# Up projection of a float32 feed-forward block: the sums of the weights on GpSimd instead of VectorE

## The chip, the cores and the metric

The kernel runs on one core of a Trainium2 chip. The metric is the device time of one execution in microseconds (us); lower is better. Engines are named as in the profile: PE is TensorE, DVE is VectorE, ACT is ScalarE, POOL is GpSimd (called Pool in the code), SP is SyncE.

## The reference

The program computes two transformer blocks on 512 tokens of width 1024 in float32. The part in question is the up projection of the first block's feed-forward layer. With `h` of 512 x 1024 and `w_up` of 1024 x 5632:

```python
def conv_ffn(h, w_up, dw_w, dw_b, w_down, b_down):
    u = dwconv(h @ w_up, dw_w, dw_b)        # depthwise, 3 taps along the tokens
    g, val = jnp.split(u, 2, axis=-1)       # 2816 columns each
    return (jax.nn.silu(g) * val) @ w_down + b_down
```

Beside it the kernel computes a matrix-vector product that the second block needs (`silu(c_2) @ ada_w_2`, 1024 x 6144, "modulation" below).

## The kernel before

Phases follow one another, each a block of instruction lists, one per engine. In `phase_ffn_up` the up projection runs over NF = 22 "pairs": pair n is one tile of 128 gate columns and 128 value columns of `w_up`, one 1 MB tile, double buffered in the two slots of `K.ws`. A pair's product is computed in Winograd's form of Strassen's scheme: tokens and inner dimension are each cut in two, and seven products of four matmuls (a 128 x 128 block of weights on 256 tokens) take the place of eight. The profile records each float32 matmul as two, so that a full pair has 56 records. The scheme needs four sums of blocks of the weights ahead of four of the products: `mix_weights` makes them, four element-wise operations of 128 x 512 each, one of them in place in the tile, the others in the free end of the same slot.

TensorE's order in pair n: products p13 and p2 (for n >= 2; those of pairs 0 and 1 are made in the phase before), p4, then a wait for the four sums and for a copy by ScalarE, then p7 (its end, `raw_mm`, lets SyncE load the tile of pair n + 2 into this slot), p6 (`sixth_mm`), p5, and the last product (`third_mm`). Behind pairs 4 to 15 stand the modulation's matmuls (`ada_products`) for one tile of `ada_w_2`. The two waits in question are

```python
                product(pe, p4, w[:, KH:KD, P:2 * P], t4)
                pe.wait_ge(K.w_mixed.sem, 4 * n + 4)
                pe.wait_ge(first_out.sem, n + 1)
```

VectorE's order in step n: `join_second`, `join_third`, `join_last` of pair n - 1 (they wait for `third_mm` and add PSUM to rows in SBUF), `side_taps` (four scalar_tensor_tensor of 128 x 511, after two `seeds` of ScalarE), `mix_weights` of pair n + 1, one small sum for the modulation, in every second step two products `gate_value`, then `join_first` of pair n. ScalarE's order in step n: the two `seeds` of pair n - 1 (L1158, after `join_last`), the copy `first_copy` (L1151) of pair n for which TensorE waits, the modulation's copy, and in every second step two silu.

GpSimd's queue in this phase: it issues the first two tiles of `ada_w_2` (2 MB each, L1241) and the modulation's bias, broadcast over the partitions (2 MB, L1245); then four rows, each broadcast to 512 KB (L225: one from `gate_rows`, three from `rows`), and waits until all four have landed (L1250). Then comes a loop over n that waits for `third_mm` of pair n, makes one operation of 128 x 1024 on the rows or on the residual (L1256 to L1266, twelve in all, needed in the next phase only), and from n = 5 on issues the next tile of `ada_w_2` into the buffer whose products are done.

The sums of pair 0 are made by VectorE in the phase before (L1038), ahead of and after the change.

Of the kernel before, what the change touches and what calls it, by code (L numbers as in the profile page):

```python
# [9 lines left out]
ALU = mybir.AluOpType  # L10
# [7 lines left out]
NT = T // P  # L18
# [10 lines left out]
NF = D_FF // P  # L29
# [42 lines left out]
def link(engine, instruction, signal):  # L72

    engine.wait_ge(signal.sem, signal.by(instruction))
# [100 lines left out]
def col(K, name, i=0, n=1):  # L175
    return K.cols[:, COLS[name] + i:COLS[name] + i + n]
# [749 lines left out]
def up_tile(K, at):  # L926

    slot = K.ws[:, at % 2, :]
    w = slot[:, 0:KD * 2 * P].rearrange("p (k m) -> p k m", k=KD)
    sums = slot[:, KD * 2 * P:KD * 2 * P + 3 * KH * P].rearrange("p (s k m) -> p s k m", s=3, k=KH)  # L930
    return w, sums


def mix_weights(K, dve, at, summed):

    dve.wait_ge(K.ws_landed[at % 2].sem, 16 * (at // 2 + 1))
    w, sums = up_tile(K, at)
    a11, a12, a21, a22 = w[:, 0:KH, 0:P], w[:, KH:KD, 0:P], w[:, 0:KH, P:2 * P], w[:, KH:KD, P:2 * P]
    link(dve, dve.tensor_tensor(sums[:, 0], a21, a22, ALU.add), summed)
    summed.by(dve.tensor_tensor(sums[:, 1], sums[:, 0], a11, ALU.subtract))  # L940
    link(dve, dve.tensor_tensor(a21, a11, a21, ALU.subtract), summed)
    summed.by(dve.tensor_tensor(sums[:, 2], a12, sums[:, 1], ALU.subtract))
# [21 lines left out]
def join_first(dve, K, n, rows):  # L964

    first = rows[:, 1, HI].unsqueeze(1).to_broadcast([P, 2, EARLY])
    return dve.tensor_tensor(rows[:, :, LO], first, quarter_pair(K, n, 0), ALU.add)


def join_second(dve, K, n, rows):  # L970

    shared = rows[:, 1, LO].unsqueeze(1).to_broadcast([P, 2, EARLY])
    return dve.tensor_tensor(rows[:, :, HI], shared, quarter_pair(K, n, 3), ALU.add)


def join_third(dve, K, n, rows):

    shared = rows[:, 1, HI].unsqueeze(1).to_broadcast([P, 2, EARLY])
    return dve.tensor_tensor(rows[:, 1, :].rearrange("p (a t) -> p a t", a=2), shared, quarter_pair(K, n, 2), ALU.add)  # L979


def join_last(dve, K, n, rows):

    return dve.tensor_tensor(rows[:, 0, HI], rows[:, 0, HI], quarters(K, n)[5], ALU.add)
# [81 lines left out]
def phase_ffn_up(nc, K, ctx):  # L1066
# [7 lines left out]
    raw_mm, sixth_mm, third_mm = sig("up_tile_used"), sig("up_sixth_summed"), sig("up_third_summed")  # L1074
    first_out, join1, join2, join3, join4 = (sig(n) for n in ("up_first_out", "up_c11", "up_u3_u4", "up_c2", "up_c12"))
    at = K.ws_taken
    rows = lambda n: K.hmid[:, n + 1:n + 3, :]
    late = FIRST + ADA_TILES
# [6 lines left out]
    with nc.Block() as block:  # L1085
# [97 lines left out]
        @block.vector  # L1183
        def _(dve):
            def gate_value(n):
                dve.wait_ge(gated.sem, n + 1)
                done.by(dve.tensor_tensor(K.hmid[:, n, :], conv(n)[0], conv(n)[1], ALU.mult))

            def side_taps(n):
                for order, half in enumerate((1, 0)):  # L1190
                    dve.wait_ge(seed.sem, 2 * n + order + 1)
                    c, u = conv(n)[half], rows(n)[:, half, :]
                    for to, fr, tap in ((slice(1, T), slice(0, T - 1), 0), (slice(0, T - 1), slice(1, T), 2)):
                        link(dve, dve.scalar_tensor_tensor(out=c[:, to], in0=u[:, fr], scalar=taps[:, n, 4 * half + tap:4 * half + tap + 1], in1=c[:, to],  # L1194
                                                           op0=ALU.mult, op1=ALU.add), conved)

            def columns(j):
                if j == 3:
                    dve.wait_ge(a2cols.sem, 4)
                    link(dve, dve.tensor_tensor(K.fold[:, 3, :], col_bank[:, 0:KD, 0], col(K, "ada_b_2", 0, KD), ALU.add), K.dve_step)  # L1200
                    link(dve, dve.tensor_tensor(K.fold[:, 2, :], col_bank[:, KD:2 * KD, 0], col(K, "ada_b_2", KD, KD), ALU.add), K.dve_step)
                    link(dve, dve.tensor_scalar(K.fold[:, 2, :], K.fold[:, 2, :], 1.0, None, ALU.add), K.dve_step)
                    link(dve, dve.tensor_tensor(K.fold[:, 2, :], K.fold[:, 2, :], col(K, "norm1_g_2", 0, KD), ALU.mult), a2out)

            def modulation(j):
                if j == 4:
                    dve.wait_ge(a2bias.sem, 16)
                if 4 <= j < ADA_TILES:
                    dve.wait_ge(a2rows.sem, j - 3)
                    row = K.arow[:, (j - 4) // 2, 512 * (j % 2):512 * (j % 2) + 512]  # L1210
                    link(dve, dve.tensor_tensor(row, row, K.bank[7], ALU.add), a2out)

            for n in range(NF + 1):
                if n:
                    dve.wait_ge(third_mm.sem, n)
                    link(dve, join_second(dve, K, n - 1, rows(n - 1)), join2)
                    join3.by(join_third(dve, K, n - 1, rows(n - 1)))
                    join4.by(join_last(dve, K, n - 1, rows(n - 1)))
                    side_taps(n - 1)
                if n + 1 < NF:  # L1220
                    mix_weights(K, dve, at + n + 1, K.w_mixed)
                columns(n - 1 - FIRST - 1)
                modulation(n - 1 - FIRST - 1)
                if n == late + 2:
                    dve.wait_ge(n2in.sem, 16)
                    link(dve, dve.tensor_scalar(K.arow[:, 2, :], K.arow[:, 2, :], 1.0, None, ALU.add), K.dve_step)
                    link(dve, dve.tensor_tensor(K.arow[:, 2, :], K.arow[:, 2, :], aw[:, 0, 0:D], ALU.mult), K.dve_step)
                if n and (n - 1) % 2:
                    gate_value(n - 2)
                    gate_value(n - 1)  # L1230
                if n < NF:
                    dve.wait_ge(first_out.sem, n + 1)
                    dve.wait_ge(sixth_mm.sem, n + 1)
                    link(dve, join_first(dve, K, n, rows(n)), join1)

        @block.gpsimd
        def _(pool):
            def ada(j):
                if j >= 2:
                    pool.wait_ge(a2mm.sem, j - 1)  # L1240
                a2in[j % 2].by(pool.dma_start(aw[:, j % 2, :], d["ada_w_2"][j]), 16)  # L1241

            ada(0)
            ada(1)
            a2bias.by(pool.dma_start(K.arow[:, :, :].rearrange("p a n -> p (a n)"), d["ada_b_2"].rearrange("a b n -> (a b n)")[2 * D:6 * D].partition_broadcast(P)), 16)  # L1245
            pool.wait_ge(K.gates_out.sem, 16)
            spread(K, pool, 0, d["gate_rows"][0, KD:2 * KD, :].rearrange("k p -> (k p)"))
            for slot, name in ((1, "b_down"), (2, "ln1_g"), (3, "ln1_b")):
                spread(K, pool, slot, d["rows"][ROWS.index(name)])
            pool.wait_ge(K.rows_landed.sem, K.rows_landed.n)  # L1250
            r = [K.row[:, i, :] for i in range(4)]
            x = [K.res[:, t, :] for t in range(NT)]
            for n in range(late):
                pool.wait_ge(third_mm.sem, n + 1)
                if n == 0:
                    link(pool, pool.tensor_tensor(r[1], r[0], r[1], ALU.mult), K.pool_step)  # L1256
                if n == 1:
                    link(pool, pool.tensor_scalar(r[3], r[3], ALPHA, 0.0, ALU.mult, ALU.add), K.pool_step)
                if n == 2:
                    link(pool, pool.tensor_tensor(r[3], r[3], r[1], ALU.add), K.pool_step)  # L1260
                if n == 3:
                    link(pool, pool.tensor_scalar(r[2], r[2], ALPHA, 0.0, ALU.mult, ALU.add), K.pool_step)
                if 4 <= n < 4 + NT:
                    link(pool, pool.tensor_tensor(x[n - 4], x[n - 4], r[2], ALU.mult), K.pool_step)
                if 4 + NT <= n < 4 + 2 * NT:
                    link(pool, pool.tensor_tensor(x[n - 4 - NT], x[n - 4 - NT], r[3], ALU.add), K.pool_step)  # L1266
                if 2 <= n - FIRST + 1 < ADA_TILES:
                    ada(n - FIRST + 1)
            pool.wait_ge(a2mm.sem, ADA_TILES)
            n2in.by(pool.dma_start(aw[:, 0, 0:D], d["norm2_g"].partition_broadcast(P)), 16)  # L1270
    K.memory.release("h_mixed0", "h_mixed1", "h_mixed2", "ffn_value", "ffn_taps", "ada2_stage", "ada_part", "ada_vec", "ada_vec2", "ada_sel", "ada_sel_rows")


# [1892 lines left out]
```

## Time and profile before

| | |
|---|---|
| median of 3 runs | 2381.17 us (2379.39 to 2381.99) |
| the profiled execution | 2377.38 us, span 2375.5 us |
| PE busy | 2179.5 us, 92% |
| DVE busy | 1284.1 us, 54% |
| POOL busy | 398.3 us, 17% |
| `phase_ffn_up` | 432 us to 740 us of the span |

A busy share is an average over phases with different limits. In a timeline each line is one run of equal instructions of an engine, with its start, its duration, and in brackets the idle time ahead of it and what ended that. Times are microseconds from the span's start.

### The profile page before, as it was taken

To read this page: it belongs to the slowest core of one execution; us is meant where nothing else is said; L and a number is where in the kernel's file an instruction comes from. 1 tells how busy PE (TensorE), PEld (TensorE's weight loads), DVE (VectorE), ACT (ScalarE), POOL (GpSimd) and SP (SyncE) were. 2 spreads that over 40 slices of the span, in tenths; PEclk is the share of its full clock that TensorE was granted. 3 is DMA by queue.
4 is the path that set the end of the run, shared out by engine and by line. 5 is a ranking of instruction groups with operands and counts; after the bars stand their busy time and mean duration, and the time that the engine had idled before them with its cause. 6 is when DMAs were issued, how large, how long until landed. Compare 5 with 4: busy or idle time off the path is not lost. (4 is left out here: it accounts for less than half of the span.)

```text
span 2375.5 us, 26957 instructions
## 1 busy us (share of the span) xinstructions
PE 2179.5 (92%) x10107; PEld 1197.1 (50%) x10107; DVE 1284.1 (54%) x2415; ACT 464.0 (20%) x916; POOL 398.3 (17%) x771
## 2 busy tenths in 40 slices
PE   6998989999999999999878899898699999999976
PEld 3444554777785455443344598545333333333332
DVE  3446862766671130002987433434876667767756
ACT  2012561121110021002325323101001111111121
POOL 0005000111000000000000000000244444444424
PEclk9999999999999999999989999998899999999998
DMA  9412100545524016952102100401299999899877
GB/s 384 184 74 80 36 1 20 230 146 209 212 80 177 36 71 251 386 231 89 38 7 105 58 2 2 177 36 54 80 385 381 424 365 409 345 416 395 366 281 297
DMA packets 68994, 446.54 MB, mean 188 GB/s; under 512 B 12275, under 2 KB 12931, under 8 KB 44065
## 3 DMA queue, kind: packets, MB, share of 16 engines
q0 software_dynamic: 36176, 254.42, 26.8%
q1 hardware_dynamic: 32722, 190.78, 20.8%
q8 instruction: 68, 1.11, 0.2%
q14 instruction: 28, 0.23, 0.0%
HBM read 416.27 MB, written 73.45 MB: 206 GB/s over the span
## 5 line engine op out<-in xcount | busy, mean ns | idle before, releaser
L2789 PE MATMUL psum<-arena 128*64 128x512 f32 (+1 forms) x1088 | 368.3, 606 | 38.1 <-DVE arena L2837 16.3
L2837 DVE STREAM_TRANSPOSE arena<-arena 32x256 f32<-32x256 f32 x832 | 362.1, 435 | 15.5 <-DMA arena<-scratch_h,arena 3.8
L960 PE MATMUL psum<-arena 128*128 128x256 f32 x1232 | 271.3, 381 | 2.0 <-PEq L999 1.9
L2789 PEld LDWEIGHTS psum<-arena 128*64 128x64 f32 (+1 forms) x1088 | 144.5, 166 | 227.0 <-issue 202.6
L960 PEld LDWEIGHTS psum<-arena 128*128 128x128 f32 x1232 | 233.9, 191 | 45.0 <-issue 13.8
L2780 PE MATMUL psum<-arena 128*64 128x512 f32 (+1 forms) x544 | 186.2, 599 | 1.1 <-ACT arena L2815 1.1
L1061 PE MATMUL psum<-arena 128*128 128x512 f32 x352 | 151.8, 592 | 0.3 <-PEq L1085 0.3
L2780 PEld LDWEIGHTS psum<-arena 128*64 128x64 f32 (+1 forms) x544 | 68.5, 163 | 113.1 <-issue 111.8
L868 PE MATMUL psum<-arena 128*128 128x512 f32 x256 | 111.3, 593 | 2.3 <-DVE arena L2397 1.5
L1416 PE MATMUL psum<-arena 128*128 128x512 f32 x256 | 110.0, 592 | 0.0
L1061 PEld LDWEIGHTS psum<-arena 128*128 128x128 f32 x352 | 66.7, 190 | 83.4 <-issue 83.3
L2843 DVE COPY arena<-psum 128x512 f32<-128x512 f32 x51 | 35.3, 691 | 132.5 <-PE psum L2780 132.5
L420 DVE SCALAR_TENSOR_TENSOR arena<-arena 128x512 f32<-128x512 f32 x120 | 94.8, 833 | 11.7 <-PEq L456 10.4
L2811 ACT ACTIVATE arena<-psum 128x256 f32<-128x256 f32 x51 | 19.6, 383 | 379.3 <-PE psum L2789 379.3
L1489 DVE COPY arena<-psum 128x512 f32 x12 | 8.3, 691 | 149.7 <-PE psum L1416 104.3
L1565 PE MATMUL psum<-arena 128*128 128x512 f32 x128 | 67.0, 654 | 14.6 <-ACT arena L1665 12.6
L1416 PEld LDWEIGHTS psum<-arena 128*128 128x128 f32 x256 | 48.7, 190 | 61.2 <-issue 61.2
L868 PEld LDWEIGHTS psum<-arena 128*128 128x128 f32 x256 | 48.1, 190 | 61.3 <-issue 59.0
L1194 DVE SCALAR_TENSOR_TENSOR arena<-arena 128x511 f32<-128x511 f32 x88 | 69.0, 784 | 15.7 <-ACT arena L1158 13.4
L1158 ACT ACTIVATE arena<-arena 128x512 f32<-128x512 f32 x44 | 33.5, 807 | 215.9 <-DVE arena L979 215.9
L2887 POOL DMA_INDIRECT arena<-in_exp_down,arena x68 | 69.2, 1018 | 34.2 <-issue 34.2
L2887 POOL DMA_INDIRECT arena<-in_exp_gu,arena x68 | 69.2, 1017 | 32.4 <-issue 32.4
(522 smaller groups left out, 3041.4 us busy)
## 6 DMA issues: line engine op xcount, KB each, us to landing
scratch_expert_out<-arena SPq DMA_DIRECT2D x18, 2048.0 KB, 18.3
scratch_expert_out<-arena SPq DMA_DIRECT2D x51, 512.0 KB, 9.1
arena<-in_w_ada SPq DMA_DIRECT2D x12, 2048.0 KB, 17.0
arena<-in_ada_w POOLq DMA_DIRECT2D x12, 2048.0 KB, 8.1
arena<-in_w_up SPq DMA_DIRECT2D x22, 1024.0 KB, 4.8
arena<-in_w_in SPq DMA_DIRECT2D x9, 2048.0 KB, 8.9
arena<-in_w_down SPq DMA_DIRECT2D x5, 2048.0 KB, 7.7
arena<-in_w_o SPq DMA_DIRECT2D x2, 2048.0 KB, 8.3
```

The costliest lines, as they stand in the source:

```text
L420: K.tap.by(dve.scalar_tensor_tensor(out=conv[:, k, :], in0=x, scalar=w, in1=conv[:, k, :], op0=ALU.mult, op1=ALU.add))
L868: last = pe.matmul(K.bank[2 * t + half], lhs[:, k, P * t:P * t + P], row(k)[:, 512 * half:512 * half + 512], start=(k == 0), stop=(k == pe ...
L960: last = pe.matmul(out, w[:, k, :], x[:, k, :], start=(k == 0), stop=(k == KH - 1))
L1061: out = pe.matmul(K.bank[2 * t + half], K.hmid[:, k, P * t:P * t + P], w[:, k % 4, 512 * half:512 * half + 512], start=(first and k == inn ...
L1194: link(dve, dve.scalar_tensor_tensor(out=c[:, to], in0=u[:, fr], scalar=taps[:, n, 4 * half + tap:4 * half + tap + 1], in1=c[:, to], op0=A ...
L1416: last = pe.matmul(K.bank[4 * s + b], w[:, k, P * b:P * b + P], K.h[:, k, :], start=(k == 0), stop=(k == KD - 1))
L1565: last = pe.matmul(K.bank[6 if m == 0 else 7], K.gw[:, m % 2, P * k:P * k + P], K.h[:, k, :], start=(k == 0), stop=(k == KD - 1))
L2780: last = pe.matmul(K.bank[5 + half][r, :], ht[:, b, P * k + r.start:P * k + r.stop], down[:, lane, D * k + 512 * half:D * k + 512 * half + ...
L2789: last = pe.matmul(K.bank[2 + s][r, :], xt[:, s, P * k + r.start:P * k + r.stop], gu[:, lane, 2 * E_FF * k:2 * E_FF * (k + 1)], start=(k = ...
L2837: last = dve.transpose(channels[c:c + 32, :, a:a + 32], tokens[a:a + 32, :, c:c + 32])
L2843: dve.tensor_copy(out[:, (s - 1) % U, 512:D], K.bank[6]).then_inc(out_dve.sem, 1)
L2887: pool.indirect_dma_start(to[:, lane, :], None, src, offset, bounds_check=EXPERTS * P - 1, oob_is_err=False).then_inc(landed_[lane].sem, 16)
```

## The change

`mix_weights` of pairs 1 to 21 leaves VectorE's list and goes into GpSimd's. That of pair 1 stands behind the issue of the bias and ahead of the four row loads. The others stand in the loop behind the wait for the four rows: the loop now waits for `third_mm` of pair n - 1, makes the sums of pair n + 1, and then does the row operation. The row operations start with n = 1 instead of 0. The wait for the rows is written twice, which changes nothing. The loads of `ada_w_2` keep their n, whose wait is now one pair earlier. After the loop come the load of `norm2_g` and the sums of pairs 17 to 21.

```diff
@@ VectorE, step n
                     side_taps(n - 1)
-                if n + 1 < NF:
-                    mix_weights(K, dve, at + n + 1, K.w_mixed)
                 columns(n - 1 - FIRST - 1)
@@ GpSimd
             a2bias.by(pool.dma_start(...))
+            mix_weights(K, pool, at + 1, K.w_mixed)
             pool.wait_ge(K.gates_out.sem, 16)
             spread(K, pool, 0, d["gate_rows"][0, KD:2 * KD, :].rearrange("k p -> (k p)"))
             for slot, name in ((1, "b_down"), (2, "ln1_g"), (3, "ln1_b")):
...
             pool.wait_ge(K.rows_landed.sem, K.rows_landed.n)
...
-            for n in range(late):
-                pool.wait_ge(third_mm.sem, n + 1)
-                if n == 0:
+            pool.wait_ge(K.rows_landed.sem, K.rows_landed.n)
+            for n in range(1, late):
+                pool.wait_ge(third_mm.sem, n)
+                mix_weights(K, pool, at + n + 1, K.w_mixed)
+                if n == 1:
                     link(pool, pool.tensor_tensor(r[1], r[0], r[1], ALU.mult), K.pool_step)
...
                 if 2 <= n - FIRST + 1 < ADA_TILES:
                     ada(n - FIRST + 1)
             pool.wait_ge(a2mm.sem, ADA_TILES)
             n2in.by(pool.dma_start(aw[:, 0, 0:D], d["norm2_g"].partition_broadcast(P)), 16)
+            for n in range(late, NF - 1):
+                pool.wait_ge(third_mm.sem, n)
+                mix_weights(K, pool, at + n + 1, K.w_mixed)
```

## Rows read from the trace of the kernel before

**Rows 1.** The page, part 1: busy time, share of the span, instructions.
```profile
PE 2179.5 (92%) x10107; PEld 1197.1 (50%) x10107; DVE 1284.1 (54%) x2415; ACT 464.0 (20%) x916; POOL 398.3 (17%) x771
```
**Rows 2.** Stretches: length, busy PE, PEld, DVE, ACT, POOL, granted clock, DMA share, GB/s.
```profile
449.70:462.00 12.30, 12.20 (x57) 10.43 (x57) 10.80 (x17) 4.33 (x6) 0.00 (x0) 1.00 0.98 398
...
486.00:726.00 240.00, 240.00 (x1193) 192.45 (x1193) 151.65 (x230) 46.17 (x79) 25.16 (x19) 1.00 0.45 165
```
**Rows 3.** Timeline of TensorE, the phase's start.
```profile
431.96 54.11 PE L960 MATMUL psum<-arena 128*128 128x256 f32 x248 [1.95 <-PEq L999]
```
**Rows 4.** Timeline of VectorE: second joins, and the sums of pair 2.
```profile
440.94 0.69 DVE L973 TENSOR_TENSOR arena<-arena,psum 128x512 f32<-128x512 f32 x1 [2.77 <-PE psum L960]
...
448.00 0.69 DVE L939 TENSOR_TENSOR arena<-arena 128x512 f32<-128x512 f32 x1 [1.60 <-DMA arena<-in_w_up]
...
462.00 0.69 DVE L973 TENSOR_TENSOR arena<-arena,psum 128x512 f32<-128x512 f32 x1 [0.64 <-PE psum L960]
...
474.09 0.69 DVE L973 TENSOR_TENSOR arena<-arena,psum 128x512 f32<-128x512 f32 x1 [0.35 <-PE psum L960]
...
515.24 0.69 DVE L973 TENSOR_TENSOR arena<-arena,psum 128x512 f32<-128x512 f32 x1 [2.77 <-PE psum L960]
...
530.16 0.69 DVE L973 TENSOR_TENSOR arena<-arena,psum 128x512 f32<-128x512 f32 x1 [2.77 <-PE psum L960]
```
**Rows 5.** Timeline of GpSimd.
```profile
433.37 0.55 POOL L1245 DMA_DIRECT2D arena<-in_ada_b  x1
433.88 0.55 POOL L225 DMA_DIRECT2D arena<-scratch_gate_rows  x1
434.40 1.59 POOL L225 DMA_DIRECT2D arena<-in_rows  x3
462.47 2.36 POOL L1256 TENSOR_TENSOR arena<-arena 128x1024 f32<-128x1024 f32 x1 [26.47 <-DMA arena<-in_rows]
464.93 1.35 POOL L1258 TENSOR_SCALAR arena<-arena 128x1024 f32<-128x1024 f32 x1
466.37 2.66 POOL L1260 TENSOR_TENSOR arena<-arena 128x1024 f32<-128x1024 f32 x1
...
515.23 2.37 POOL L1264 TENSOR_TENSOR arena<-arena 128x1024 f32<-128x1024 f32 x1 [11.60 <-PE psum L960]
```
**Rows 6.** L225 in 425:480, then in 210:230: time from issue to landing.
```profile
DMA to landing us min/median/max: 22.8/24.2/27.0
...
DMA to landing us min/median/max: 3.9/4.3/4.7
```
**Rows 7.** DMA issues: bias at 433.37, tile of `w_up` at 456.75; us to landing.
```profile
arena<-in_ada_b POOLq DMA_DIRECT2D x1, 2048.0 KB, 22.3
...
arena<-in_w_up SPq DMA_DIRECT2D x1, 1024.0 KB, 7.5
```
**Rows 8.** Groups of GpSimd: busy us, mean ns, idle before.
```profile
L1690 POOL TENSOR_TENSOR arena<-arena 128x256 f32<-128x256 f32 x16 | 9.8, 612 | 98.0 <-DVE arena L1737 98.0
```
**Rows 9.** TensorE after idle times, and granted clock of stretches behind them.
```profile
128.22 3.64 PE L244 MATMUL psum<-arena 128*32 128x512 f32 x16 [4.75 <-DMA arena<-in_w_ada]
198.87 7.11 PE L673 MATMUL psum<-arena 128*128 128x256 f32 x16 [7.15 <-PEq L456]
...
132.00:134.00 2.00, 2.00 (x3) 0.96 (x4) 0.00 (x0) 0.52 (x1) 0.00 (x0) 0.50 0.00 0
...
198.80:201.00 2.20, 2.13 (x5) 1.80 (x6) 2.13 (x4) 1.53 (x2) 2.17 (x1) 0.50 0.01 4
201.00:203.00 2.00, 2.00 (x4) 0.77 (x4) 2.00 (x4) 0.71 (x2) 1.93 (x2) 0.67 0.00 0
```
**Rows 10.** The side taps of VectorE: all 88 (ns min/median/max), and pair 2's four.
```profile
L1194 DVE SCALAR_TENSOR_TENSOR arena<-arena x88: 749/751/2726, 443.3 to 731.0; 128x511 f32<-128x511 f32 x88
...
464.29 6.07 DVE L1194 SCALAR_TENSOR_TENSOR arena<-arena 128x511 f32<-128x511 f32 x4 [0.55 <-ACT arena L1158]
```
**Rows 11.** Timeline of ScalarE: the copy of pair 4.
```profile
477.03 0.36 ACT L1151 ACTIVATE arena<-psum 128x256 f32<-128x256 f32 x1
```

More of the change, by code:

```diff
@@ L1252, in _ @@
             x = [K.res[:, t, :] for t in range(NT)]
-            for n in range(late):
-                pool.wait_ge(third_mm.sem, n + 1)
-                if n == 0:
+            pool.wait_ge(K.rows_landed.sem, K.rows_landed.n)
[3 more added lines that the diff above has]
+                if n == 1:
                     link(pool, pool.tensor_tensor(r[1], r[0], r[1], ALU.mult), K.pool_step)
-                if n == 1:
+                if n == 2:
                     link(pool, pool.tensor_scalar(r[3], r[3], ALPHA, 0.0, ALU.mult, ALU.add), K.pool_step)
-                if n == 2:
+                if n == 3:
                     link(pool, pool.tensor_tensor(r[3], r[3], r[1], ALU.add), K.pool_step)
-                if n == 3:
+                if n == 4:
                     link(pool, pool.tensor_scalar(r[2], r[2], ALPHA, 0.0, ALU.mult, ALU.add), K.pool_step)
[L1263 to L1266, printed above, removed]
+                if 5 <= n < 5 + NT:
+                    link(pool, pool.tensor_tensor(x[n - 5], x[n - 5], r[2], ALU.mult), K.pool_step)
+                if 5 + NT <= n < 5 + 2 * NT:
+                    link(pool, pool.tensor_tensor(x[n - 5 - NT], x[n - 5 - NT], r[3], ALU.add), K.pool_step)
                 if 2 <= n - FIRST + 1 < ADA_TILES:
```

## The prediction

> **What bounds the kernel now.** The page comes first, for the shares [rows 1]: TensorE is busy 92% of the span, VectorE 54%, GpSimd 17%. Those are averages, so the second view is the busy time by stretches of the phase. From 486 to 726 us TensorE is busy 240.00 of 240.00 us at full granted clock, VectorE 151.65; in pair 2 (449.70 to 462.00) TensorE lacks 0.10 us [rows 2]. The timeline of TensorE shows one run of 248 matmul records from 431.96 without a break [rows 3]. In this phase TensorE sets the end, and VectorE, which the change relieves, is ahead of it: on its timeline the second join starts when TensorE's last product ends, after an idle time [rows 4]. What is taken off VectorE can therefore give back 0.1 us, the one gap, and nothing else. The question becomes what the work does on its new engine, so the last views are GpSimd's timeline and its transfers [rows 5 to 7].
>
> From the second joins a clock of the phase can be made. They start some 0.2 us after the pair's last product. They stand at 440.94 for pair 0, 462.00 for pair 2 and 474.09 for pair 3 [rows 4]. So a pair takes 12.09 us, and one of its seven products 12.09 / 7 = 1.73 us. With the modulation behind it a pair takes 530.16 - 515.24 = 14.92 us. TensorE needs the four sums of a pair when p4 is done, that is four products before the pair's end: for pair 2 at 461.8 - 4 x 1.73 = 454.9 us.
>
> **Removed from VectorE.** Twenty-one times four operations of 0.69 us [rows 4], 2.8 us a pair. They lie beside a full TensorE, so this is worth nothing on the path. In the early pairs VectorE also no longer stands waiting for the tile of pair 2 until 448.00 [rows 4]; that too is off the path, but for the 0.1 us.
>
> **Price of the four sums on GpSimd.** The trace has no GpSimd tensor_tensor of 128 x 512. It has one of 256 elements at 612 ns [rows 8] and of 1024 at 2.37 us [rows 5]. On the line between them 512 elements cost 612 + 256 x (2370 - 612) / 768 = 1198 ns. Four are 4.8 us, with 0.1 us between linked operations (462.47 + 2.36 = 464.83, and the next starts at 464.93 [rows 5]) 5.1 us. Bounds: the operation can't cost less than 0.61 us (half its size) nor more than 2.37 us (twice its size), 2.7 to 9.8 us for four. Two of the operands are strided, and I keep the line's value.
>
> **Pair 1's sums.** They start when the bias is issued, at 433.9 [rows 5], and end at 439.0. TensorE wants them after p4 of pair 1, at 440.7 + 1.73 = 442.4. This costs nothing, with 3.4 us to spare. What is queued behind them on GpSimd are the four row loads, whose issue moves from 433.9 to 439.0, 5.1 us later.
>
> **Pair 2's sums: here the time goes.** They now stand behind GpSimd's wait for the four rows. Before, that wait covered 26.47 us of nothing urgent and ended at 462.47 [rows 5]; row operations had until the next phase. Now it holds up sums that TensorE needs at 454.9, so TensorE must stop. For how long depends on the landing. The rows landed 22.8 to 27.0 us after issue, while such a row alone took 3.9 to 4.7 [rows 6]: they stood in line. The bias issued ahead of them landed at 433.4 + 22.3 = 455.7 [rows 7], the first row at 433.9 + 22.8 = 456.7, the last at 462.5. The transfers ran at 0.98 of the DMA engines and 398 GB/s [rows 2]. A row that is issued at 439 to 441 still finds the bias ahead of it, so the later issue should cost nothing. One competitor goes: the tile of `w_up` asked for at 456.75 (1 MB, 7.5 us [rows 7]) is asked for after p7 of pair 2, which hasn't run. The four rows, 2.1 MB, at 398 GB/s take 5.3 us from 455.7, and are there at 461.0. Bounds for the landing: 461.0 below, 462.5 if nothing goes faster, 462.5 + 5.1 = 467.6 if they slip by the whole delay. I take 461.0.
>
> GpSimd then starts at 461.1, ends the sums at 466.2, and TensorE goes on at 466.4, 0.2 us for the signal as with the joins. Its stall beyond the old order is 466.4 - 454.9 = 11.5 us.
>
> **The clock after the stall.** In the stretches behind idle times of 4.75 and 7.15 us the granted clock was 0.50, that is 1.2 instead of 2.4 GHz [rows 9]. After 7.15 us of idle, TensorE resumed at 198.87, and the clock was 0.50 until 201.0 and 0.67 on average until 203.0: 2.13 + 1.33 = 3.5 us at half speed, 1.75 us lost. After 4.75 us it was still 0.50 up to 134.0, 5.8 us and 2.9 lost. I take 1.75, between 1 and 2.9.
>
> **Pair 3 and after.** GpSimd follows pair 2's sums with its first row operation (2.4) and pair 3's sums (5.1): 466.2 + 7.7 = 473.9. TensorE ends pair 2 at 466.4 + 6.9 + 1.75 = 475.1 and wants pair 3's sums at 480.3. Pair 4's sums run from about 475.4 to 480.5 and are wanted at 492.4. The stall comes once.
>
> In the steady part the sums of pair n + 1 start at the end of pair n - 1 and are wanted 12.1 + 5.2 = 17.3 us later (20.1 with the modulation). GpSimd needs 5.1, with a row operation 7.5: at least 9 us to spare. The last load, `norm2_g`, and its wait for the modulation's last product stand ahead of pair 17's sums, and take 3 us of that. The loads of `ada_w_2` go out some 10 us earlier in the cycle, at 7.7 us after a pair's end, beside a tile of `w_up`. If that tile lands as slowly as the one at 456.75, 7.5 us [rows 7], it comes at the moment GpSimd wants it or little later; the 9 us cover it.
>
> **VectorE beside GpSimd.** One of the four side taps of pair 2 took 2.73 us instead of 0.75, while GpSimd's tensor_tensor of 2.66 us ran from 466.37 [rows 5, 10]. Joins have one input in PSUM; the one at 515.24 kept its 0.69 us beside GpSimd's operation at 515.23 [rows 4, 5]. So side taps wait for GpSimd. At worst they run after all of its work: sums and row operation end 7.8 us after the pair's end, side taps 10.9, then one modulation sum (0.7), two gate products (1.4) and the first join (0.7) 13.7. That is under 14.92. Without row operation the side taps end at 8.4 of 12.09 us, as the sums did before. Only pairs 3 and 4 have row operations and 12.09 us: late by 1.0. What is late next is ScalarE's copy, done at 477.39 [rows 11], while TensorE wants it at 473.9 + 3 x 1.73 = 479.1. That slack of 1.7 us covers it. Cost nothing; with the slack gone, 1 us.
>
> **Sum.** 11.5 + 1.75 - 0 = 13.2 us. Against its own execution 2377.4 + 13.2 = 2390.6; that execution lay 3.8 us under the median of the runs, so the forecast is 2381.2 + 13.2 = 2394.4. No later phase hides it, since the phase ends on TensorE.
>
> **The rivals.**
>
> A, the forecast: one stall at pair 2, landing between 461.0 and 462.5, total 12 to 16 us. 2393 to 2397.5. Chance 0.74.
>
> B, the rows slip with their issue. Then they land at 467.6, the stall is 18.1 and the sum 19.8: 2401. For it: the delay is real; against it: the line ahead of them. Chance 0.13.
>
> C, the two engines hold each other off all along. The SBUF page of the Trainium skill ("SBUF — State Buffer", Who interferes with whom) says that a VectorE instruction with two SBUF inputs and a GpSimd one that reads SBUF exclude each other for their whole length; by that rule, the trace agrees (2.73 against 0.75 us). Whether it costs anything hangs on the operation's length. At 2.37 us each the sums take 9.8, with row operation 12.3, side taps, gate products and joins end at 18.2, against 14.92 + 1.7: 1.6 us a pair in eight pairs, 13 us. The first stall grows by 4.7, and pair 1's sums end at 443.7, 1.3 late. 2394.4 + 19 = 2413. Against it: 612 ns at 256. Chance 0.08.
>
> D, no stall, the other side: not slower. It needs the rows at 454.9 - 5.3 = 449.6 or sooner. If each were served as quickly as the early ones (4.7 us after issue [rows 6]), the last, issued at 440.6, would be there at 445.3, the change would cost nothing and give 0.1: 2381. Only if the queue served them ahead of 6 MB asked for earlier; the rows before show the opposite. Chance 0.05, a fifth of it a measured gain from run to run.
>
> **Range and chances.** A with the clock's bounds (1 or 2.9 instead of 1.75) and B give 2392 to 2401; with the scatter of the runs before (1.8 us below the median, 0.8 above) 2391.5 to 2402. The bound is 0.2%, 4.8 us, about what a measurement of this kernel can tell from no change. Slower: A, B, C, 0.95. Same 0.04, faster 0.01.
>
> **What the profile after would show.** TensorE idle once, some 11.5 us from 454.7 on, released by GpSimd's line 942. GpSimd's first row wait ending near 461 and pair 2's sums right behind, 1.2 us each. Granted clock 0.5 for some 3.5 us after. Later pairs at 12.1 and 14.9 us. VectorE's busy time down by 58 us less stretched side taps. The prediction is wrong if GpSimd's row wait ends at 449 or at 467, if the sums are far from 1.2 us, or if pairs from 5 on are longer than 14.92.

## The result and the profile after

The changed kernel took 2399.27 us in the median of four runs (2398.47 to 2401.77), the kernel before 2380.28 beside it (2379.01 to 2381.99): ratio 1.0074, 95% interval 1.006 to 1.0089. The forecast was 2394.4 with a range of 2391.5 to 2402. Direction and range held; 5 us of the 19 were not in the sum.

GpSimd's timeline after the change, the phase's start (start, duration, instruction, idle time ahead and its releaser):

```profile
433.38 0.55 POOL L1243 DMA_DIRECT2D arena<-in_ada_b  x1
433.93 1.29 POOL L939 TENSOR_TENSOR arena<-arena 128x512 f32<-128x512 f32 x1
...
437.87 1.27 POOL L942 TENSOR_TENSOR arena<-arena 128x512 f32<-128x512 f32 x1
439.08 0.58 POOL L225 DMA_DIRECT2D arena<-scratch_gate_rows  x1
439.65 1.57 POOL L225 DMA_DIRECT2D arena<-in_rows  x3
462.16 1.26 POOL L939 TENSOR_TENSOR arena<-arena 128x512 f32<-128x512 f32 x1 [20.94 <-DMA arena<-in_rows]
...
466.05 1.26 POOL L942 TENSOR_TENSOR arena<-arena 128x512 f32<-128x512 f32 x1
467.27 2.34 POOL L1257 TENSOR_TENSOR arena<-arena 128x1024 f32<-128x1024 f32 x1
```

The wait for the rows still ends at 462 (462.47 in [rows 5]), though the loads are issued 5.2 us later. Behind it now stand pair 2's sums, until 467.3. TensorE's timeline after the change answers to the unbroken run of [rows 3]:

```profile
431.98 22.69 PE L960 MATMUL psum<-arena 128*128 128x256 f32 x104 [1.97 <-PEq L999]
467.37 33.59 PE L960 MATMUL psum<-arena 128*128 128x256 f32 x144 [12.70 <-POOL arena L942]
...
502.74 12.35 PE L960 MATMUL psum<-arena 128*128 128x256 f32 x56
...
517.67 12.35 PE L960 MATMUL psum<-arena 128*128 128x256 f32 x56
```

There is one stop of 12.70 us, released by GpSimd's line 942, and then pairs of 14.93 us (502.74 to 517.67) as before (14.92). The stretches around the stop (length, busy PE, PEld, DVE, ACT, POOL, granted clock, DMA share, GB/s) show the clock:

```profile
454.70:458.00 3.30, 0.00 (x0) 0.00 (x0) 1.65 (x3) 0.70 (x2) 0.00 (x0) 1.00 1.02 369
458.00:460.00 2.00, 0.00 (x0) 0.00 (x0) 0.00 (x0) 0.00 (x0) 0.00 (x0) 0.57 0.75 289
460.00:467.30 7.30, 0.00 (x0) 0.00 (x0) 0.00 (x0) 0.00 (x0) 4.98 (x5) 0.50 0.02 8
467.37:470.00 2.63, 2.63 (x6) 2.18 (x7) 0.00 (x0) 0.00 (x0) 2.55 (x2) 0.50 0.00 0
470.00:472.00 2.00, 2.00 (x6) 1.55 (x6) 0.00 (x0) 0.00 (x0) 1.92 (x2) 0.51 0.00 0
472.00:474.00 2.00, 2.00 (x11) 1.77 (x10) 0.56 (x1) 0.00 (x0) 1.92 (x3) 1.00 0.81 270
486.00:725.00 239.00, 239.00 (x1189) 191.17 (x1188) 156.25 (x169) 47.90 (x81) 129.51 (x88) 1.00 0.43 164
```

TensorE resumes at 1.2 GHz and works at that level for 4.6 us, then at 2.4 GHz. From 486 on it is busy throughout, as in [rows 2]. The down projection starts at 740.90 instead of 726.01: 14.9 us. The span, however, is 24.4 us longer (2399.9 against 2375.5), so that 9.5 us must have come after this phase. Part of the experiments is about these.

### The profile page after: what moved, and what is told of

Read it like the earlier page. It is cut to its first block and busy times, and to the rows that moved or that the text cites. A ratio compares the mean times of both kernels' runs of the same rounds, so it can differ in the third digit from the quotient of the medians.

```text
span 2399.9 us, 26963 instructions
## 1 busy us (share of the span) xinstructions
PE 2191.9 (91%) x10107; PEld 1202.8 (50%) x10107; DVE 1274.7 (53%) x2331; ACT 465.0 (19%) x916; POOL 519.0 (22%) x855
## 5 line engine op out<-in xcount | busy, mean ns | idle before, releaser
L1061 PE MATMUL psum<-arena 128*128 128x512 f32 x352 | 151.8, 592 | 0.3 <-PEq L1085 0.3
L1194 DVE SCALAR_TENSOR_TENSOR arena<-arena 128x511 f32<-128x511 f32 x88 | 108.7, 1235 | 15.7 <-ACT arena L1158 13.4
L868 PE MATMUL psum<-arena 128*128 128x512 f32 x256 | 113.8, 604 | 2.3 <-DVE arena L2401 1.5
L1420 PE MATMUL psum<-arena 128*128 128x512 f32 x256 | 110.0, 592 | 0.0
L420 DVE SCALAR_TENSOR_TENSOR arena<-arena 128x512 f32<-128x512 f32 x120 | 91.2, 803 | 11.5 <-PEq L456 10.2
L1569 PE MATMUL psum<-arena 128*128 128x512 f32 x128 | 69.3, 673 | 13.6 <-ACT arena L1669 11.6
```

The costliest lines, as they stand in the source:

```text
L420: K.tap.by(dve.scalar_tensor_tensor(out=conv[:, k, :], in0=x, scalar=w, in1=conv[:, k, :], op0=ALU.mult, op1=ALU.add))
L868: last = pe.matmul(K.bank[2 * t + half], lhs[:, k, P * t:P * t + P], row(k)[:, 512 * half:512 * half + 512], start=(k == 0), stop=(k == pe ...
L1061: out = pe.matmul(K.bank[2 * t + half], K.hmid[:, k, P * t:P * t + P], w[:, k % 4, 512 * half:512 * half + 512], start=(first and k == inn ...
L1420: last = pe.matmul(K.bank[4 * s + b], w[:, k, P * b:P * b + P], K.h[:, k, :], start=(k == 0), stop=(k == KD - 1))
L1569: last = pe.matmul(K.bank[6 if m == 0 else 7], K.gw[:, m % 2, P * k:P * k + P], K.h[:, k, :], start=(k == 0), stop=(k == KD - 1))
```

## The experiments

Of each profile the table has four lengths: the up projection (TensorE's first product of the phase to the first down product), from there to the sparse attention's first matmul, the sparse attention to the first matmul of the phase behind it, and the rest of the span. The last column is not of the profiles: it is the ratio of the kernel's run times to those of the kernel before measured beside it, with its 95% interval. Times in the text are medians of such runs.

| kernel | up projection | next | sparse attention | rest | span | ratio to before |
|---|---|---|---|---|---|---|
| before, first profile | 294.05 | 380.7 | 159.8 | 1109.0 | 2375.5 | |
| before, second | 295.04 | 380.7 | 165.6 | 1112.8 | 2386.5 | 1.0005 (0.999 to 1.002) |
| before, third | 294.12 | 380.7 | 160.4 | 1113.1 | 2381.2 | 1.0004 (0.9989 to 1.0019) |
| changed, first profile | 308.92 | 380.7 | 165.8 | 1112.5 | 2399.9 | 1.0074 (1.006 to 1.0089) |
| changed, second | 308.67 | 380.7 | 166.0 | 1113.0 | 2402.7 | 1.0077 (1.0055 to 1.0099) |
| changed, third | 309.22 | 380.7 | 165.7 | 1112.4 | 2401.3 | 1.0081 (1.0063 to 1.0099) |
| pair 2's sums alone | 309.17 | 380.7 | 162.8 | 1112.2 | 2397.3 | 1.0066 (1.0045 to 1.0087) |
| row wait later, first | 293.71 | 380.7 | 160.6 | 1112.4 | 2379.7 | 0.9988 (0.9974 to 1.0002) |
| row wait later, second | 293.71 | 380.7 | 160.8 | 1109.0 | 2375.8 | 0.9999 (0.9984 to 1.0014) |
| rows first | 296.72 | 380.7 | 160.9 | 1112.6 | 2384.7 | 1.0008 (0.9993 to 1.0023) |
| 34 more matmuls, first | 308.38 | 380.7 | 163.2 | 1112.9 | 2399.0 | 1.0077 (1.0055 to 1.0099) |
| 34 more matmuls, second | 308.36 | 380.7 | 163.1 | 1112.2 | 2392.6 | 1.0072 (1.0052 to 1.0091) |
| 16 more matmuls | 300.73 | 380.7 | 159.8 | 1113.3 | 2389.0 | 1.002 (1.0003 to 1.0036) |
| sums twice | 297.89 | 380.7 | 166.2 | 1112.2 | 2389.2 | 1.0022 (1.0004 to 1.0041) |

**The row wait behind pair 3's sums.** GpSimd still makes the sums of pairs 1 to 21.

```diff
-            pool.wait_ge(K.rows_landed.sem, K.rows_landed.n)
             for n in range(1, late):
                 pool.wait_ge(third_mm.sem, n)
                 mix_weights(K, pool, at + n + 1, K.w_mixed)
-                if n == 1:
+                if n == 2:
+                    pool.wait_ge(K.rows_landed.sem, K.rows_landed.n)
+                if n == 2:
                     link(pool, pool.tensor_tensor(r[1], r[0], r[1], ALU.mult), K.pool_step)
...
```

(every later row operation one n later too)

> GpSimd still makes the sums of pairs 1 to 21, but its wait for the four rows stands behind pair 3's sums, and each row operation one pair later still. The theory of the wait says: pair 2's sums run from about 449.5 to 454.6 us, TensorE goes on at 454.7 to 455.0, and the whole loss goes: the time before, 2380 us, within 2 us. The rival, that the work on GpSimd beside VectorE costs something in every pair, says that 3 us or more of the 19 us stay, and pairs longer than 12.1 or 14.9 us.

Its GpSimd timeline:

```profile
448.47 1.26 POOL L939 TENSOR_TENSOR arena<-arena 128x512 f32<-128x512 f32 x1 [6.84 <-DMA arena<-in_w_up]
...
452.39 1.77 POOL L942 TENSOR_TENSOR arena<-arena 128x512 f32<-128x512 f32 x1
456.69 1.45 POOL L939 TENSOR_TENSOR arena<-arena 128x512 f32<-128x512 f32 x1 [2.52 <-DMA arena<-in_w_up]
...
463.14 2.37 POOL L1257 TENSOR_TENSOR arena<-arena 128x1024 f32<-128x1024 f32 x1 [0.75 <-DMA arena<-in_rows]
```

and its TensorE, one run again:

```profile
432.38 53.77 PE L960 MATMUL psum<-arena 128*128 128x256 f32 x248 [1.92 <-PEq L999]
```

Pair 2's sums end at 454.2, ahead of p7, and TensorE never stops. The median was 2380.33 (before: 2383.96). The whole loss is gone with the wait, while all the work is still on GpSimd. Twenty-one sets of sums off VectorE give 0.3 us of up projection against the first profile of before (293.71 against 294.05), and 1.3 against its second (295.04). That one has a stop at pair 2 that the first, with its gap of 0.10 us, hardly shows:

```profile
456.11 31.32 PE L960 MATMUL psum<-arena 128*128 128x256 f32 x144 [1.09 <-ACT arena L1151]
```

There VectorE waited for the tile of pair 2 until 449.36 (448.00 in [rows 4]) before it made the sums and, behind them, the joins; ScalarE's copy, for which TensorE waits, came last. With the sums on GpSimd the joins do not stand behind that tile. The first interval of this kernel leaned to faster, so it was run again:

> The kernel with the row wait behind pair 3's sums again, for a second interval against the kernel before: the first was 0.9988 (0.9974 to 1.0002). The theory that this phase is bound by TensorE says within 1 us of the kernel before (up projection 293.7 us against 294.05 to 295.0); a real gain of the relief of VectorE would show again as 3 us or more, with a shorter up projection.

2380.86 beside 2381.14, ratio 0.9999, up projection 293.71 again. In the times that is no gain that these runs can tell from zero. VectorE was not the bound of this phase but for the 0.1 to 1.1 us at pair 2.

**Pair 2's sums alone on GpSimd.** The kernel before, with one set moved behind the row wait; TensorE waits for it by a semaphore of its own, `pair2`.

```diff
-                if n + 1 < NF:
+                if n + 1 < NF and n + 1 != 2:
                     mix_weights(K, dve, at + n + 1, K.w_mixed)
...
+            pool.wait_ge(third_mm.sem, 1)
+            mix_weights(K, pool, at + 2, pair2)
             for n in range(late):
```

> The kernel before, with the sums of pair 2 alone made by GpSimd, behind its wait for the rows (a semaphore of their own); all the others stay on VectorE, and the row loads are issued as before. If the one stall is all that the change costs, this kernel has it too: TensorE idle for 12 to 13 us before pair 2's p7, 14 to 15.5 us by the end of the up projection, time 2395 to 2400 us. If the other twenty sets of sums on GpSimd cost a part, this kernel is 3 us or more faster than the changed one. If the rows land sooner for being issued 5 us earlier (the rival of a slipping issue), the stall is up to 5 us shorter than the changed kernel's 12.7.

```profile
434.92 1.60 POOL L225 DMA_DIRECT2D arena<-in_rows  x3
462.81 1.26 POOL L939 TENSOR_TENSOR arena<-arena 128x512 f32<-128x512 f32 x1 [26.29 <-DMA arena<-in_rows]
```

```profile
468.02 33.70 PE L960 MATMUL psum<-arena 128*128 128x256 f32 x144 [12.85 <-POOL arena L942]
```

Median 2398.74, ratio 1.0066; the up projection is 309.17 us, that of the changed kernel 308.67 to 309.22. One set of four operations makes the entire loss of the phase, the other twenty add nothing to it that these profiles show. The kernel also decides the rival of a slipping issue. Here the rows are issued 5 us sooner than in the changed kernel, and they land 30.1 us after GpSimd's first issue (432.75 to 462.81), there 29.9 (432.25 to 462.16).

**The row loads ahead of the modulation's tiles.**

```diff
+            pool.wait_ge(K.gates_out.sem, 16)
+            spread(K, pool, 0, d["gate_rows"][0, KD:2 * KD, :].rearrange("k p -> (k p)"))
+            for slot, name in ((1, "b_down"), (2, "ln1_g"), (3, "ln1_b")):
+                spread(K, pool, slot, d["rows"][ROWS.index(name)])
             ada(0)
             ada(1)
```

> The four row loads are issued ahead of the two tiles of the modulation's weights and the bias; the wait for them stays where the change put it, ahead of pair 2's sums. The theory that the rows wait in a line behind 6 MB says: they land by 442 us instead of 462, GpSimd doesn't wait for them at all, and the time is that before, 2380 us, within 2 us. The rival, that the landing hangs on something else than the order in the queue, says a landing after 450 us and a stall that remains.

```profile
434.63 1.59 POOL L225 DMA_DIRECT2D arena<-in_rows  x3
436.19 1.07 POOL L1239 DMA_DIRECT2D arena<-in_ada_w  x2
...
452.85 1.27 POOL L939 TENSOR_TENSOR arena<-arena 128x512 f32<-128x512 f32 x1 [9.84 <-DMA arena<-in_w_up]
```

The rows now land 3.8 to 9.2 us after issue (17.5 to 21.3 in the changed kernel), by 445 at the latest (442 was expected), so they do wait in the queue's order. GpSimd no longer waits for them. But something else came last, which I had not written down: the tile of pair 2 took 15.2 us to land and GpSimd's wait for it ended at 452.85 instead of 448.47 in the kernel with the later wait. TensorE stood 1.46 us for that tile and 1.01 us for pair 2's sums. The up projection is 2.7 us longer than before. The expected 2380 us within 2 was missed: the time was 2386.47 (before: 2383.96, ratio 1.0008), which says no more than "much less than 19".

**How much slack is there?** The kernel with the later row wait, and from pair 5 on eight operations instead of four.

```diff
+    for _ in range(2):
         link(dve, dve.tensor_tensor(sums[:, 0], a21, a22, ALU.add), again)
...
```

> The kernel with the row wait behind pair 3's sums, and from pair 5 on eight operations on GpSimd for the sums instead of four (repeated ones give the same values). The theory of slack says: GpSimd needs about 10.5 us a pair plus 2 for collisions plus 2.8 for a row operation, still under 14.92, and is wanted 17 to 20 us after it starts, so that the time stays within 3 us of that kernel's 2380. The rival, that the collisions on VectorE already leave it no room, says that pairs get longer: 0.5 us or more each, 8 us or more in sum, first in the pairs of 12.1 us.

TensorE's timeline has one break, and VectorE's shows what it comes from:

```profile
697.34 32.92 PE L975 MATMUL psum<-arena 128*128 128x256 f32 x144 [2.34 <-ACT arena L1166]
```

```profile
677.84 0.69 DVE L988 TENSOR_TENSOR arena<-arena,psum 128x512 f32<-128x512 f32 x1 [2.40 <-PE psum L975]
...
680.19 5.84 DVE L1209 SCALAR_TENSOR_TENSOR arena<-arena 128x511 f32<-128x511 f32 x4 [0.61 <-ACT arena L1173]
686.06 1.65 DVE L1239 TENSOR_SCALAR arena<-arena 128x1024 f32<-128x1024 f32 x1
687.75 2.17 DVE L1240 TENSOR_TENSOR arena<-arena 128x1024 f32<-128x1024 f32 x1
689.95 3.32 DVE L1202 TENSOR_TENSOR arena<-arena 128x512 f32<-128x512 f32 x2
693.20 0.68 DVE L982 TENSOR_TENSOR arena<-arena,psum 128x512 f32<-128x512 f32 x1
693.90 0.69 DVE L988 TENSOR_TENSOR arena<-arena,psum 128x512 f32<-128x512 f32 x1
```

The up projection takes 297.89 us, 4.2 more than 293.71, all at the stop ahead of pair 19's p7; every other pair kept its length. In its step 18 VectorE has two more operations of 1024 elements (L1239, L1240) beside the side taps and the gate products, all stretched by GpSimd. The second join of pair 18 at 693.90 is 4.0 us late (the one before stood at 677.84, and 677.84 + 12.09 = 689.93), ScalarE's copy for pair 19 with it, and TensorE waits 2.34 us for the copy. The rest of the 4.2 is the clock: granted 0.50 from 697.34 to 700 and 0.85 to 702. This is the chain that the prediction named as "late next". The median was 2388.45, ratio 1.0022. Neither theory's expectation came true in full. The time is 8 us over that kernel's 2380 where 3 were expected at most, though only 4.2 of them lie in this phase; and the rival's longer pairs did not come. The slack holds for the sums as they are; a loss in this phase appears only after they have been doubled, and then once.

**Where the rest of the 24.4 us comes from.** The changed kernel's second profile, then the kernel before again:

> The changed kernel once more, for a second profile. The first theory says that the change itself costs one stall before pair 2's p7 and the slow clock behind it, 14.9 us by the end of the up projection, and that what the first profile showed beyond that (24.4 - 14.9 = 9.5 us, all after 1107 us) is scatter of the granted clock between executions. It expects the same 14.9 us at the end of the up projection within 0.5 us, and another amount after it, between 0 and 9 us. The rival says that the shift of the later phases against the clock itself costs the 9.5 us: then they come again, within 2 us. Time: 2397 to 2402 us by both.

> The kernel before once more, for its second profile: how far do two executions of the same kernel differ in the stretch from the sparse attention's first matmul (1106.72 us before) to the first matmul of the next phase (159.8 us before; 165.8 and 166.0 in the two profiles of the changed kernel) and from there to the end (1109.0 before; 1112.5 and 1113.0 after)? If scatter of the granted clock makes the 6 us, this profile may well differ from 159.8 by several us. If not, it shows 159.8 within 1 us. Either way the time is 2380 us within 5.

The changed kernel's second profile has it again: sparse attention and rest together are 10.2 us longer than in the first profile of before (1279.0 against 1268.8). But so are they, by 9.6 us, in the second profile of before (1278.4), which has 165.6 us of sparse attention where the first had 159.8, with the same instructions. TensorE's timeline at its start, in the first profile of before and in the second:

```profile
1106.72 0.98 PE L1544 MATMUL psum<-arena 128*128 128x128 f32 x4 [3.69 <-PEq L1398]
1107.63 1.24 PE L1553 MATMUL psum<-arena 32*128 32x256 f32 x8
1108.80 1.84 PE L1565 MATMUL psum<-arena 128*128 128x512 f32 x2
1110.57 0.70 PE L1553 MATMUL psum<-arena 32*128 32x256 f32 x4
```

```profile
1108.07 1.09 PE L1544 MATMUL psum<-arena 128*128 128x128 f32 x4 [3.68 <-PEq L1398]
1109.09 1.23 PE L1553 MATMUL psum<-arena 32*128 32x256 f32 x8
1110.26 2.07 PE L1565 MATMUL psum<-arena 128*128 128x512 f32 x2
1112.26 1.22 PE L1553 MATMUL psum<-arena 32*128 32x256 f32 x4
```

After the same idle time of 3.7 us the matmuls go at 1.2 GHz in both. A pair of 128x512 matmuls then takes 1.12 us in the first profile from 1111 on, and in the second still 2.08 at 1113. In the changed kernel the low clock lasts until about 1131:

```profile
1121.90:1131.00 9.10, 9.10 (x30) 3.41 (x28) 2.94 (x7) 3.08 (x6) 0.57 (x1) 0.52 0.92 268
1131.00:1146.00 15.00, 15.00 (x66) 4.83 (x64) 11.78 (x22) 8.11 (x12) 4.61 (x9) 1.00 0.55 189
```

So the length of this phase varies by 6 us without any edit. Stretches of 2 us from its first matmul on divide all fourteen profiles into two kinds. In the eight with 162.8 us or more the granted clock was 0.50 in each of the first four; in the six with 160.9 or less it was back at 0.85 to 1.00 in the third. What lies between 162.8 and 166.2 within the eight is not explained by that. Whether a later start makes the long form likelier was asked with a shift that has no stall, matmuls whose result is overwritten, ahead of pair 2:

```diff
+                    if n == 2:
+                        for extra in range(34):
+                            pe.matmul(p13, w[:, extra % KH, 0:P], K.h[:, extra % KH, LO],
+                                      start=(extra % KH == 0), stop=(extra % KH == KH - 1 or extra == 33))
```

> The kernel before with 34 more matmuls of 128 x 256 ahead of pair 2's products (their sums are overwritten): TensorE never stops, and everything after comes 14.7 us later, as in the changed kernel. If the shift of the later phases against the clock makes the 6 us in the sparse attention, that stretch takes 165 to 167 us here, and the time is 2399 to 2402 us. If the 6 us were scatter, or something that only a stall leaves behind, the stretch takes 159.8 to 161 us and the time is 2395 us.

> As shift_15 with 16 more matmuls, 6.9 us. If the later phases run by the length of their own work alone, the time is 2387 us and the stretch of the sparse attention 159.8 us. If it depends on when it starts, the stretch differs from 159.8 us by a second amount, anywhere between 159 and 167 us.

> The shift without a stall for a second profile: up projection 308.4 us, TensorE busy throughout. The first was timed 18 us slower than before for 14.3 us in the up projection. If that surplus of 4 us belongs to the later start, it is there again, with a sparse attention of 163 us or more; if it was scatter of this one call, the time is 2396 to 2398 us beside a kernel before of 2382.

With 34 matmuls the up projection is 14.3 us longer than before, TensorE busy all along, and the time was 2400.41 and 2399.05, 18.3 and 17.9 us over the kernel before measured beside it. The sparse attention took 163.2 and 163.1 us, between the two values that the first expectation had for its two theories (165 to 167, and 159.8 to 161). With 16 the phase is 6.7 us longer, the time 5.5 us (2387.65 against 2382.13), and the sparse attention takes 159.8. Two last profiles:

> The changed kernel for a third profile. The up projection takes 308.7 to 309.2 us again, 14.6 to 14.9 us more than before, whatever the later stretches do. The stretch of the sparse attention took 159.8 and 165.6 us in two profiles of the kernel before, 165.8 and 166.0 in two of the changed one. If it is scatter alone, a third of the changed one can fall anywhere from 159.8 to 166; if the later start makes the slower value likelier, it is 163 or more again. Time 2398 to 2404 us.

> The kernel before for a third profile: up projection 294 to 295 us; sparse attention 159.8 to 166 us if it is scatter, with a value under 163 likelier than in the changed kernel if the start matters. Time 2380 to 2385 us.

All three profiles of the changed kernel have 165.7 to 166.0; those of before have 159.8, 165.6 and 160.4. The times of the changed kernel beside the kernel before, 2399.27 to 2402.86, are 18.9 to 21.0 us longer where the up projection is 14.5 longer. In all, the six profiles whose sparse attention starts at 1117 us or later lie at 162.8 or more. Of the eight where it starts at 1116 or earlier, six lie at 160.9 or less, two at 165.6 and 166.2. That speaks for a share of the later start beside scatter. What decides between the short and the long stretch at the low clock is not shown.

## Why the prediction was right, and where its sum fell short

Means of the three profiles of each kernel close the account: spans 2381.1 and 2401.3, 20.2 us apart. The up projection makes 308.9 - 294.4 = 14.5 of it, the sparse attention 165.8 - 161.9 = 3.9, the rest of the span 1.0, and the phases ahead, which no edit touches, 0.8.

- *The bound.* Right in the main. With all the work moved and no stall, the up projection is 293.71 us, against 294.05 to 295.04 in the profiles of before. The 0.1 us foreseen is what the one profile read for it showed; the same place cost 1.09 us in another.
- *Pair 1's sums.* Right: done at 439.1 (439.0 foreseen), no wait.
- *Price of the sums.* 1.26 us each alone, 1.20 foreseen by the line between 256 and 1024 elements; from 462.16 to 467.31 the four took 5.15 (5.1). The GPSIMD Engine Reference of the Trainium skill (Engine selection) has GpSimd at about half VectorE's speed for two inputs; the trace agrees, 1.26 against 0.69 us.
- *The landing.* The place and the mechanism were right. The instant was 462.16, foreseen 461.0. The step that failed is the one competitor fewer: a tile of `w_up` less on the way was to bring the rows sooner. It was gone (between 440 and 467 SyncE issues one tile, at 444.34), and the rows still took until 462. The packets by queue (packets, MB, share of the 16 engines' time) show that it had hardly competed. In the kernel before, from 458 to 459 and then from 460 to 461:

```profile
q0 software_dynamic: 105, 0.40, 104.7%
...
q1 hardware_dynamic: 49, 0.40, 94.6%
q0 software_dynamic: 12, 0.04, 10.1%
```

and in the changed kernel, from 460 to 461:

```profile
q0 software_dynamic: 10, 0.03, 8.1%
```

q0 is GpSimd's queue, q1 SyncE's. The tile asked for at 456.75 moved nothing before 459, when the rows were nearly through. From 459 to 462 GpSimd's queue moved 62 packets beside the tile and 75 without it, and its last ones came after 461 in both, in the changed kernel with the engines 4% busy. So the last of the rows' packets do not wait for a share of the rate, and dividing 2.1 MB by 398 GB/s does not give their end. What holds back the last packets is not shown.
- *The stall.* TensorE went on at 467.37, foreseen 466.4; beyond the old p7 at 454.9 that is 12.5 us, foreseen 11.5.
- *The clock.* The step was right, its term too small: 4.6 us at half speed, 2.3 us lost, foreseen 1.75 with bounds of 1 and 2.9. Stall and clock give 14.8 of the measured 14.9.
- *Later pairs.* Right: the stall comes once, and pairs keep 12.1 and 14.9 us. The tiles of `w_up` did become late beside the modulation's, up to holding GpSimd for 11.0 us, and the slack covered it.
- *VectorE beside GpSimd.* The cost was nothing, as foreseen. The sentence on its busy time, "down by 58 us less stretched side taps", gave no size. The stretch took most of it: 38 us in the side taps (69.0 us before, 107.2 after) and some 6 in the gate products.

A wait of the changed kernel, then the side taps of the kernel before, then groups of the changed kernel (busy us, mean ns) show the last two points:

```profile
POOL arena L939 <- DMA arena<-in_w_up: 57.0, 6, 11.0
```

```profile
L1194 DVE SCALAR_TENSOR_TENSOR arena<-arena 128x511 f32<-128x511 f32 x88 | 69.0, 784 | 15.7 <-ACT arena L1158 13.4
```

```profile
L1194 DVE SCALAR_TENSOR_TENSOR arena<-arena 128x511 f32<-128x511 f32 x86 | 107.2, 1246 | 15.6 <-ACT arena L1158 13.4
L941 POOL TENSOR_TENSOR arena<-arena 128x512 f32<-128x512 f32 x21 | 34.2, 1629 | 0.0
L942 POOL TENSOR_TENSOR arena<-arena 128x512 f32<-128x512 f32 x21 | 31.9, 1519 | 1.6
```

Six waits for a tile make 57.0 us, the longest 11.0; none reached TensorE. The side taps average 1246 ns instead of 784, and the third and fourth sums 1629 and 1519 instead of 1260. VectorE is busy 184.2 us in the phase, 192.1 before: moving 58 us off it freed 8.

- *The path behind the phase.* That the loss is the whole one, since "no later phase hides it", is right but half the question. A later phase added to it: 3.9 us in the sparse attention by the means, its granted clock low for longer. The forecast 2394.4 and the measured 2399.27 differ by 4.9 us. Of these the up projection's terms are 1.3 (14.5 - 13.2) to 1.7 (14.9 - 13.2), and the rest lies there and in scatter. The measured time lies above the 2397.5 that the forecast's own case (A) allows. It is inside the range because that reaches up to B's 2401, and B's mechanism did not occur: so much of the range's holding is luck.
- *The range's own sum.* A with 1 us for the clock in place of 1.75 gives 2393.7 and not 2392, so that the lower end comes to 2391.9, not 2391.5. Nothing hangs on it.

Rival B (the landing slips with the issue) fell with pair 2's sums alone. Rival C (collisions cost time in each pair) fell with the later row wait; the collisions are real, but it takes doubled sums to lose 4 us by them. Rival D needed rows that are served ahead of what was asked for earlier; they landed early only where they were issued first.

## What to carry to other kernels

When work moves to another engine's queue, read what that queue waits for at this place, and ask who waits behind. A wait that cost nothing because only idle work stood behind it (26 us here, for operations needed only in the next phase) becomes a stall of the critical engine as soon as one urgent operation is put there. Where the profile shows the critical engine full and the relieved one not, little is to be had from the relief, here 0.3 to 1.3 us of the phase. If such a move is wanted anyway, the non-urgent wait goes behind the urgent work: the same change with the row wait behind the next pair's sums cost nothing. One profile is not enough to read a gap of 0.1 us as all that an engine costs, nor a surplus behind the edited phase as the edit's doing: other profiles of the same kernel had 1.1 us and 9.6 us there.

## What the runs showed of the hardware that was not expected

- GpSimd and VectorE slow each other in both directions when both read two operands from SBUF: GpSimd's 1.26 us operation takes 1.63 in the mean of the third sums and 1.77 in a line above, VectorE's 0.75 us side tap up to 2.73. The SBUF page of the Trainium skill ("SBUF — State Buffer", Who interferes with whom) has the second of two such instructions blocked until the first ends; the trace agrees, since the queues alternate here and each is delayed by the other's instruction. So the offload of 58 us was worth 8 us of VectorE's time. With the sums doubled an operation of VectorE with one operand in SBUF was stretched as well (L1239, 1.65 us for 0.69).
- The price of an idle time of TensorE is not a constant. After the same 3.7 us of idle ahead of the sparse attention the granted clock was 0.50 for 3.6 us in one profile of the kernel before and for about 9 us in another, and TensorE was busy all through both.
- A 1 MB transfer asked for by SyncE at 456.75, while GpSimd's queue held the 16 engines 99 to 105% busy, moved no packet until 459. Leaving it out did not bring the four broadcast rows sooner by more than 0.3 us (462.16 against 462.47).
